# A decoder layer on eight cores: its opening, one low half on GpSimd, and its order of steps set anew

## The chip, the cores and the metric

The kernel runs as one program on all 8 cores of one Trainium2 chip. Every core computes 64 of the 512 tokens of the output and holds a window of 512 tokens (its own 64 last) for what must be seen of the past; no core talks to another. The metric is the device time of the slowest core in microseconds, lower is better. Engines are called PE (TensorE, matmul), DVE (VectorE), ACT (ScalarE), POOL (GpSimd) and SP (SyncE, which issues most transfers).

## The reference

One layer: a SwiGLU feed-forward at half weight, a mixer of two branches, a second SwiGLU, and a last RMSNorm.

```
x = x + 0.5 * swiglu_1(rms_norm(x))                       # D=1024, FF=2816
p = rms_norm(x) @ w_in                                    # z, xBC, dt, q, k, v, indexer, two gates
A = Mamba-2 branch: causal conv, SiLU, chunked scan over 4 groups of 8 heads, SiLU(z) gate, group RMSNorm
B = indexer scores -> 128 best keys per query -> softmax attention with ALiBi, 16 heads
x = x + (sigmoid(gs) * (A @ W_pA) + sigmoid(ga) * (B @ W_pB)) @ w_out
x = x + 0.5 * swiglu_2(rms_norm(x))
out = rms_norm(x)
```

All inputs and outputs are float32.

## The kernel before

**Panels.** All weights are laid out by the host as 240 panels of 128 x 1024 numbers (512 KB), in the order in which PE uses them. SP loads panel after panel into raw slots in SBUF (at first 4, in the end 25, as regions of memory come free), and waits before each load until the slot's last panel is done with.

**Split halves.** To multiply float32 numbers at PE's fast rate, each panel is split in two: ACT copies it to a rounded high half `wH` (L737, `split_hi`), DVE subtracts that from the raw panel to get the low half `wL` (L1002, `split_lo`), and activations are split alike (`aH`, `aL`). A product is then high x high, high x low and low x high. The ring of split slots is 4 deep, from the mixer on 5. A few low halves are made by POOL (L639, `low_half`, the table `POOL_LOW`). A panel in the set `WHOLE` is not split: PE multiplies it as plain float32 straight from its raw slot (L1410); it needs neither ACT nor DVE, and holds its raw slot until PE is done.

**Stages.** `up1` (44 panels, the gate and up products of the first feed-forward, lines L1382 to L1384 with the weights stationary and 512 tokens moving), `down1` (24), then the mixer, where steps of many kinds are interleaved: 24 window products `B`, `C`, `x` over 512 tokens, each with an evacuation and a convolution on DVE; own products (`own.*`, L1413 and L1414, 64 tokens stationary in both halves, 512 columns of weights moving, four panels to a unit, then a `turn` that folds and transposes); and small steps (scores, transposes, states, softmax). Then `att`, `ssm`, `out`, and the second feed-forward `up2`, `down2`, all of the own kind.

**Order.** One list of steps, `MIXER_ON` behind `STEPS`, is the order on every engine. Each engine walks it and does its share of each step. Three tables move work of ACT and DVE within it: `ACT_LATE` and `DVE_LATE` name behind which step a follow-up operation is issued, and `HOLD` names steps at which no panel is split. Engines work strictly in order, so an operation that waits holds up all behind it.

**Opening.** SP issues the input x in four transfers of 512 KB (two blocks of 128 rows each), with panel 0 behind the first, then panel 1 and on. PE first runs 28 multiplications of a constant (L1422, `WARM`), which nothing reads. Then it multiplies panel 0 (`up1.0`) block by block as x comes in, waiting on `alo_done` for each block, and after it panel 1 (`up1.1`), all 8 blocks in a row. Then comes a sum of squares (`sum.0`, L1434), and panel 2. DVE adds up the squares (L1135), waits for six small constants (`const_loaded`), makes the low half of panel 3, and takes the reciprocal of the norm (L1151). POOL issues the six constants' transfers (L602, L604) at the very start.

## Time and profile before

| | us |
|---|---|
| median of three runs (804.4 to 820.77) | 804.85 |
| the profiled execution, its own time | 806.38 |
| span of its slowest core, core 7 | 804.6 |
| spans of the other cores | 798.6 to 804.5 |

The profile is of one execution; its own time is 1.8 us more than the span of its slowest core, from the first to the last instruction. A page of the profile lists busy time per engine; further views list who waited for whom, instructions in order of time, stretches, transfers, and the chain of waits that ended last. A matmul row's duration runs on into the next one's, so the pace is read from starts, or from counts in a stretch.

### The profile page before, as it was taken

The numbers are of one execution on the slowest core, as the hardware profiler recorded it, in microseconds if no ns is written. First come the engines' busy times: TensorE is split into PE (matmuls) and PEld (weight loads), VectorE is DVE, ScalarE is ACT, GpSimd is POOL, SyncE is SP. The second block draws the span as 40 slices with busy tenths as digits, with TensorE's granted clock in tenths as the row PEclk, the third lists the DMA queues.
The fourth block names the chain that finished last, engine by engine and source line by source line (L and its number), as shares of the span: only waits on it lengthen the run. The fifth ranks groups of instructions, "written<-read, shape, count | busy, mean of one in ns | idle before, by whom it ended". The sixth has DMA issues, their size and how long they took to land.

```text
span 804.6 us, 9616 instructions; the slowest of 8 cores (798.6 to 804.6 us)
## 1 busy us (share of the span) xinstructions
PE 791.4 (98%) x3616; PEld 621.4 (77%) x3616; DVE 476.9 (59%) x620; ACT 393.7 (49%) x523; POOL 126.0 (16%) x139
## 2 busy tenths in 40 slices
PE   8999999999999999999999999999999999999997
PEld 6688888888888888888886777777788786677774
DVE  2843333333333243333498798898876777769982
ACT  3632223232332232222445465778767586578873
POOL 3122112221222100000240122140030022000000
PEclk8999999999999999999999999999999999999998
DMA  8332332223222322232363357544623789999990
GB/s 213 133 117 93 105 96 89 80 103 104 85 96 72 115 79 96 94 99 88 131 187 127 106 183 226 194 131 152 213 80 131 240 284 313 335 323 343 320 340 26
DMA packets 35806, 127.54 MB, mean 159 GB/s; under 512 B 4192, under 2 KB 4512, under 8 KB 35760
## 3 DMA queue, kind: packets, MB, share of 16 engines
q1 hardware_dynamic: 35424, 126.80, 48.1%
q8 instruction: 29, 0.48, 0.3%
q0 software_dynamic: 192, 0.11, 0.2%
q14 instruction: 17, 0.14, 0.1%
q10 hardware_dynamic: 144, 0.02, 0.0%
HBM read 126.64 MB, written 0.26 MB: 158 GB/s over the span
## 4 chain that ended last, share of the span: by engine, by line
PE 92%; DMA 4%; DVE 1%; ACT 1%; issue 1%; SPq 1%; DVEq 0%; ACTq 0%
PE bank L1382 21%; PE bank L1383 21%; PE bank L1384 21%; PE bank L1413 6%; PE bank L1414 6%; PE bank L1410 5%; DMA raw<-w 4%; PE bank L1504 3%; PE bank L1546 1%; PE bank L1571 1%; PE bank L1578 1%; PE bank L1566 1%; PE bank L1528 1%; PE bank L1523 1%; DVE sqacc L1135 1%
## 5 line engine op out<-in xcount | busy, mean ns | idle before, releaser
L1002 DVE TENSOR_TENSOR wL<-raw,wH 128x1024 fp32r<-128x1024 f32 (+1 forms) x207 | 255.7, 1258 | 190.4 <-ACT wH L737 189.1
L737 ACT ACTIVATE wH<-raw 128x1024 fp32r<-128x1024 f32 (+1 forms) x212 | 214.3, 1039 | 68.3 <-PE bank L1384 57.1
L1382 PE MATMUL bank<-aH,wH 128*128 128x512 f32 (+1 forms) x568 | 226.2, 398 | 3.3 <-DVE aL L1127 3.0
L1383 PE MATMUL bank<-aL,wH 128*128 128x512 f32 (+1 forms) x568 | 222.1, 391 | 0.0
L1384 PE MATMUL bank<-aH,wL 128*128 128x512 f32 (+1 forms) x568 | 222.1, 391 | 0.0
L1382 PEld LDWEIGHTS bank<-aH,wH 128*128 128x128 f32 x568 | 107.7, 190 | 32.2 <-DVE aL L1127 4.7
L1383 PEld LDWEIGHTS bank<-aL,wH 128*128 128x128 f32 x568 | 107.7, 190 | 25.1 <-issue 1.4
L1384 PEld LDWEIGHTS bank<-aH,wL 128*128 128x128 f32 x568 | 107.6, 189 | 24.7
L1382 PE MATMUL bank<-hH,wH 128*128 128x512 f32 x176 | 69.8, 396 | 0.0
L1384 PE MATMUL bank<-hH,wL 128*128 128x512 f32 x176 | 69.8, 396 | 0.0
L1383 PE MATMUL bank<-hL,wH 128*128 128x512 f32 x176 | 69.8, 396 | 0.0
L801 ACT ACTIVATE hH<-hid 128x512 fp32r<-128x512 f32 x22 | 13.9, 632 | 113.0 <-POOL hid L652 113.0
L1413 PE MATMUL bank<-wH,aS 128*128 128x512 f32 x152 | 67.4, 443 | 1.3 <-issue 1.3
L1414 PE MATMUL bank<-wL,aS 128*128 128x512 f32 x152 | 60.4, 398 | 0.0
L652 POOL TENSOR_TENSOR hid<-gate_a,up_s 128x512 f32<-128x512 f32 x22 | 28.4, 1292 | 185.7 <-DVE up_s L1008 160.1
L797 ACT ACTIVATE gate_a<-gate_s 128x512 f32<-128x512 f32 x22 | 13.9, 632 | 56.5 <-DVE gate_s L1008 56.5
L1383 PEld LDWEIGHTS bank<-hL,wH 128*128 128x128 f32 x176 | 33.1, 188 | 8.1
L1384 PEld LDWEIGHTS bank<-hH,wL 128*128 128x128 f32 x176 | 33.1, 188 | 8.1
L1382 PEld LDWEIGHTS bank<-hH,wH 128*128 128x128 f32 x176 | 33.1, 188 | 8.1
L1008 DVE TENSOR_TENSOR up_s<-bank,rstd 128x512 f32<-128x512 f32 x22 | 15.2, 691 | 40.0 <-PE bank L1384 40.0
L1413 PEld LDWEIGHTS bank<-wH,aS 128*128 128x128 f32 x152 | 28.8, 190 | 12.1 <-issue 6.9
L904 ACT ACTIVATE yc<-xp,convc 128x512 f32<-128x512 f32 x20 | 16.3, 814 | 44.1 <-DVE xp L1008 42.6
(268 smaller groups left out, 938.3 us busy)
## 6 DMA issues: line engine op xcount, KB each, us to landing
raw<-w SPq DMA_DIRECT2D x221, 512.0 KB, 5.7
raw<-w SPq DMA_DIRECT2D x16, 448.0 KB, 3.2
xT<-xT_in SPq DMA_DIRECT2D x4, 512.0 KB, 12.8
raw<-w SPq DMA_DIRECT2D x2, 444.0 KB, 3.3
raw<-w SPq DMA_DIRECT2D x1, 296.0 KB, 2.7
outT<-xsk SPq DMA_DIRECT2D x2, 128.0 KB, 1.8
convc<-convc POOLq DMA_DIRECT2D x1, 60.0 KB, 8.1
gains<-gains ACTq DMA_DIRECT2D x1, 16.0 KB, 6.0
```

The costliest lines, as they stand in the source:

```text
L652: gp.tensor_tensor(hid[:], gate_a[:], up_s[:], ALU.mult).then_inc(hid_done, 1)
L737: A(wH[SPLIT_OF[p]][:, 0:WIDTH[p]], raw[SLOT_OF[p]][:, 0:WIDTH[p]], ACT.Copy).then_inc(hi_done, 1)
L904: A(yc[n % 3][:], xp[n % 2][:, 3:], ACT.Identity, bias=convc[:, blk, 4:5], scale=convc[:, blk, 3:4])\
L1002: V.tensor_tensor(wL[SPLIT_OF[p]][:, 0:WIDTH[p]], raw[SLOT_OF[p]][:, 0:WIDTH[p]], wH[SPLIT_OF[p]][:, 0:WIDTH[p]].bitcast(F32), ALU.subtrac ...
L1008: return V.tensor_tensor(dst, out_of(step)[:, 0:cols.stop - cols.start], rstd[:, cols], ALU.mult)
L1382: mm(out, h, rh(b), start=first and b == 0, stop=False)
L1383: mm(out, h, rl_(b), start=False, stop=False)
L1384: ins = mm(out, l, rh(b), start=False, stop=last and b == blocks - 1)
L1410: ins = mm(out, halves[:, 2 * k + b].bitcast(F32), raw[SLOT_OF[p]][:, cols], start=k == 0 and b == 0, stop=k == k_last and b == 1)
L1413: mm(out, halves[:, 2 * k + b], wH[SPLIT_OF[p]][:, cols], start=k == 0 and b == 0, stop=False)
L1414: ins = mm(out, halves[:, 2 * k + b], wL[SPLIT_OF[p]][:, cols], start=False, stop=k == k_last and b == 1)
L1504: ins = mm(out[:, j * w_:(j + 1) * w_], tm[n % TM_RING][:, j * P:(j + 1) * P], fold, start=True, stop=True)
```

## The change

1. **The opening.** `OPEN = 2`: panels 0 and 1 are loaded and split in halves of four blocks, interleaved with x, and multiplied together: for each pair of x blocks, PE does panel 0's two blocks and then panel 1's. Order of transfers on SP: x block 0, panel 0 first half, x block 1, panel 1 first half, x blocks 2-3, x blocks 4-5, panel 0 second half, panel 1 second half, x blocks 6-7, then panel 2 and on. ACT and DVE split these halves between the blocks of x. `sum.0` moves behind `up1.2` on PE; `WARM` goes from 28 to 14.
2. **The constants.** POOL issues the six small transfers only when x has landed wholly.
3. **POOL.** `POOL_LOW` has one panel, `ssm.3.0`, instead of five; the four of them that are still split go to DVE, the fifth (`own.z0.3`) is now whole.
4. **Whole panels.** 25 instead of 28: in the mixer 8 as before, in `ssm` and `out` 7 instead of 9, in `up2` and `down2` 10 instead of 11.
5. **The order.** `MIXER_ON`, `HOLD`, `ACT_LATE`, `DVE_LATE` and `ROUNDS` are new tables; the steps and their amounts of work are the same. One round of the top-128 search moves from `x.3` to `x.7`.
6. Two waits on DVE of operations that DVE itself has issued before (`conv_done`, `h2lo_done`).

```diff
-WARM = 28
+WARM = 14
+OPEN = 2
...
 POOL_LOW = table("""
-own.q1.3:x.0 own.z0.3:x.3 own.ga0.0:C.1 own.ga0.1:x.4 own.ga1.0:x.6
+ssm.3.0:xtr.13
 """)
...
-            for k in range(4):
-                sp.dma_start(xT[:, 2 * k:2 * k + 2], x[:, 2 * k:2 * k + 2]).then_inc(x_loaded[k], 16)
-                if k == 0:
-                    load(0)
-            for p in range(1, N_PANELS):
+            for c in range(4):
+                half = slice(c // 2 * 4 * P, (c // 2 + 1) * 4 * P)
+                if c:
+                    sp.dma_start(xT[:, 2 * c:2 * c + 2], x[:, 2 * c:2 * c + 2]).then_inc(x_loaded[c + 1], 16)
+                for p in range(OPEN):
+                    if c == 0:
+                        sp.dma_start(xT[:, p], x[:, p]).then_inc(x_loaded[p], 16)
+                    if c % 2 == 0:
+                        sp.dma_start(raw[SLOT_OF[p]][:, half], w[p, :, half]).then_inc(first_loaded[OPEN * (c // 2) + p], 16)
+            for p in range(OPEN, N_PANELS):
                 load(p)
...
+            pool.wait_ge(x_loaded[4], 16)
+            for t, name in ((convc, "convc"), (normc, "normc"), (dskc, "dskc"), (pad, "pad")):
+                pool.dma_start(t[:], const[name]).then_inc(const_loaded, 16)
...
+            def opening(units):
+
+                for c in range(4):
+                    for p in range(OPEN):
+                        pe.wait_ge(first_lo, OPEN * (c // 2) + p + 1)
+                        for b in (2 * c, 2 * c + 1):
+                            pe.wait_ge(alo_done, b + 1)
+                            h, l = wH[SPLIT_OF[p]][:, b * P:(b + 1) * P], wL[SPLIT_OF[p]][:, b * P:(b + 1) * P]
+                            out = out_of(units[p])[:]
+                            mm(out, h, aH[:, b], start=b == 0, stop=False)
+                            mm(out, h, aL[:, b], start=False, stop=False)
+                            ins = mm(out, l, aH[:, b], start=False, stop=b == KD - 1)
+                        if c == 3:
+                            ins.then_inc(panel_done, 1)
...
+                    if n >= 2:
+                        dve.wait_ge(conv_done, n - 1)
```

PE at the opening, before: the constant's multiplications, then panel 0 (`wH_53`, `wL_57`); panel 1 is `wH_54`, `wL_58` and stands 24 rows further on.

```order
L1422 MATMUL bank<-ones 128x128 x28
L1382 MATMUL bank<-aH,wH_53 128x512
L1383 MATMUL bank<-aL,wH_53 128x512
L1384 MATMUL bank<-aH,wL_57 128x512
L1382 MATMUL bank<-aH,wH_53 128x512
L1383 MATMUL bank<-aL,wH_53 128x512
```

The same place after:

```order
L1461 MATMUL bank<-ones 128x128 x14
...
L1423 MATMUL bank<-aH,wH_53 128x512
L1424 MATMUL bank<-aL,wH_53 128x512
L1425 MATMUL bank<-aH,wL_57 128x512
L1423 MATMUL bank<-aH,wH_54 128x512
L1424 MATMUL bank<-aL,wH_54 128x512
L1425 MATMUL bank<-aH,wL_58 128x512
```

Six matmuls of panel 0 (two blocks of x) are now followed by six of panel 1, four times over, so that each pair of x blocks carries twelve matmuls instead of six.

POOL at the start, after (the six transfers stood behind `MEMSET sqacc` before):

```order
L636 MEMSET small 128x5
L640 DMA convc<-convc 128x120
L640 DMA normc<-normc 128x16
L640 DMA dskc<-dskc 128x16
L640 DMA pad<-pad 128x1
L642 DMA rowc<-dt_bias 128x32
L642 DMA rowc<-a_log 128x32
L667 TENSOR_TENSOR hid<-gate_a,up_s 128x512
```

They are now the last thing ahead of the first feed-forward, and wait for x.

PE between `out` and `up2`, before: the last `out` panel (`wH_56`), then the two `oturn` steps (`fold`), then `up2` (operand `aS_154`).

```order
L1413 MATMUL bank<-wH_56,mS 128x512
L1414 MATMUL bank<-wL_60,mS 128x512
L1504 MATMUL bank<-fold_68,tm_125 128x64 x4
L1504 MATMUL bank<-fold_68,tm_124 128x64 x4
L1413 MATMUL bank<-wH_109,aS_154 128x512
L1414 MATMUL bank<-wL_110,aS_154 128x512
```

The same place after:

```order
L1551 MATMUL bank<-fold_68,tm_125 128x64 x4
L1449 MATMUL bank<-raw_160,mS 128x512 x2
L1452 MATMUL bank<-wH_54,aS_154 128x512
L1453 MATMUL bank<-wL_58,aS_154 128x512
L1551 MATMUL bank<-fold_68,tm_124 128x64 x4
L1449 MATMUL bank<-raw_176,aS_154 128x512 x2
```

The last `out` panel, now whole, stands behind the first `oturn`, and the first `up2` panel ahead of the second.

## Rows read from the trace of the kernel before

**Rows 1.** The page, part 1: busy us, share of span, instructions.

```profile
PE 791.4 (98%) x3616; PEld 621.4 (77%) x3616; DVE 476.9 (59%) x620; ACT 393.7 (49%) x523; POOL 126.0 (16%) x139
```

**Rows 2.** Waits of PE: us in total, times, longest.

```profile
PE bank L1382 <- DVE aL L1127: 3.0, 1, 3.0
PE bank L1413 <- issue: 1.3, 1, 1.3
```

**Rows 3.** PE in order of time, opening: start, us, what, idle before.

```profile
14.87 0.79 PE L1382 MATMUL bank<-aH,wH 128*128 128x512 f32 x1 [2.98 <-DVE aL L1127]
...
29.40 1.10 PE L1434 MATMUL bank<-sqacc,ones 128*128 128x512 f32 x2 [0.87 <-DVE sqacc L1135]
29.93 0.80 PE L1382 MATMUL bank<-aH,wH 128*128 128x512 f32 x1
```

**Rows 4.** Stretches of the opening: busy (x) per engine, PEclk, DMA share, GB/s.

```profile
13.60:17.00 3.40, 2.13 (x5) 1.75 (x6) 1.55 (x3) 1.93 (x4) 0.00 (x0) 0.55 0.93 239
17.00:20.40 3.40, 3.40 (x8) 1.90 (x7) 1.91 (x3) 1.83 (x4) 0.00 (x0) 0.50 0.85 314
```

**Rows 5.** Longer stretches, columns PE, PEld, DVE, ACT, POOL, clock, DMA, GB/s.

```profile
100.00:150.00 50.00, 50.00 (x215) 40.21 (x214) 18.80 (x18) 14.84 (x20) 11.82 (x10) 1.00 0.27 87
450.00:500.00 50.00, 50.00 (x228) 37.96 (x227) 44.35 (x77) 28.17 (x35) 14.81 (x11) 1.00 0.47 154
700.00:750.00 50.00, 48.66 (x218) 36.26 (x217) 41.20 (x48) 40.22 (x55) 0.00 (x0) 0.97 1.00 332
750.00:780.00 30.00, 29.76 (x134) 22.12 (x133) 27.82 (x32) 25.69 (x35) 0.00 (x0) 1.00 0.98 326
```

**Rows 6.** ACT in order of time, opening.

```profile
19.02 1.33 ACT L818 ACTIVATE aH<-xT,gains 128x512 fp32r<-128x512 f32 x2 [1.57 <-DMA xT<-xT_in]
...
21.55 1.06 ACT L737 ACTIVATE wH<-raw 128x1024 fp32r<-128x1024 f32 x1 [0.22 <-DMA raw<-w]
22.52 4.26 ACT L823 ACTIVATE xsq<-xT 128x512 f32<-128x512 f32 x8
```

**Rows 7.** DVE in order of time, opening.

```profile
19.77 1.41 DVE L1127 SCALAR_TENSOR_TENSOR aL<-xT,gains,aH 128x512 fp32r<-128x512 f32 x2 [1.49 <-ACT aH L818]
...
24.58 4.67 DVE L1135 TENSOR_TENSOR sqacc<-xsq,sqacc 128x512 f32<-128x512 f32 x6
```

**Rows 8.** POOL in order of time, first and last of the six constants.

```profile
1.43 0.74 POOL L602 DMA_DIRECT2D convc<-convc  x1
...
4.28 0.56 POOL L604 DMA_DIRECT2D rowc<-a_log  x1
```

**Rows 9.** Transfers from 0 to 30 us: KB each, median us to landing.

```profile
convc<-convc POOLq DMA_DIRECT2D x1, 60.0 KB, 8.1
...
rowc<-a_log POOLq DMA_DIRECT2D x1, 16.0 KB, 11.3
```

**Rows 10.** The chain of waits from 740 us: start, us, what.

```profile
742.78 0.23 PE bank L1414
743.02 1.72 PE bank L1410 x4
...
767.88 18.99 DMA raw<-w
786.89 1.07 ACT wH L737
787.98 1.22 DVE wL L1002
...
792.37 0.23 PE bank L1413
```

**Rows 11.** Line L639: POOL's low halves, ns min/median/max.

```profile
L639 POOL TENSOR_TENSOR wL<-raw,wH x5: 2357/2390/2402, 453.7 to 531.4; 128x1024 fp32r<-128x1024 f32 x5
```

**Rows 12.** DVE in order of time, a low half beside POOL's first.

```profile
456.60 1.61 DVE L1002 TENSOR_TENSOR wL<-raw,wH 128x1024 fp32r<-128x1024 f32 x1
```

**Rows 13.** PE in order of time, the first `up2` panel.

```profile
710.21 0.70 PE L1413 MATMUL bank<-wH,aS 128*128 128x512 f32 x1 [1.34 <-issue]
```

More of the change, by code:

```diff
@@ L219 @@
     _slots.rotate(-1)
-HI_COUNT = [sum(not whole(q) for q in range(_n + 1)) for _n in range(N_PANELS)]
+HI_COUNT = [sum(not whole(q) for q in range(OPEN, _n + 1)) for _n in range(N_PANELS)]
 POOL_LOW = table("""
-own.q1.3:x.0 own.z0.3:x.3 own.ga0.0:C.1 own.ga0.1:x.4 own.ga1.0:x.6
+ssm.3.0:xtr.13
 """)
@@ L227 @@
 POOL_LOWS = {PANEL[s] for s in POOL_LOW}
-DVE_COUNT = [sum(not whole(q) and q not in POOL_LOWS for q in range(_n + 1)) for _n in range(N_PANELS)]
+DVE_COUNT = [sum(not whole(q) and q not in POOL_LOWS for q in range(OPEN, _n + 1)) for _n in range(N_PANELS)]
 POOL_COUNT = [sum(q in POOL_LOWS for q in range(_n + 1)) for _n in range(N_PANELS)]
@@ L307 @@
-logit.5:cb.2 logit.6:logit.7 logit.7:xtr.9 low.0:own.z3.1 low.1:x.13 low.2:att.3.1 low.3:ssm.4.1
+C.0:own.q0.2 C.1:turn.q1 C.2:xtr.7 C.3:ptr.7 conv.0:turn.qi conv.1:turn.q0 conv.2:btr.0 conv.3:own.z0.0
+conv.4:own.z0.2 conv.5:own.z1.0 conv.6:own.ga0.0 conv.7:own.ga0.3 conv.8:turn.ga0 conv.9:logit.1
+conv.10:own.ga1.1 conv.11:state.1 conv.12:y.1 conv.13:xtr.8 conv.14:logit.7 conv.15:own.gs1.2 conv.16:att.0.1
+conv.17:btr.3 conv.18:xtr.12 conv.19:att.3.1 gss.0:ptr.0 gss.1:logit.6 gss.2:att.2.0 gss.3:gss.3 hid.0:up2.2.1
@@ L308 @@
+hid.1:up2.3.0 hid.2:up2.4.2 hid.3:up2.6.0 hid.4:up2.6.3 hid.5:up2.8.1 hid.6:up2.8.2 hid.7:down2.6.1
+hid.8:up2.10.2 hid.9:up2.10.2 hid.10:down2.10.0 logit.0:logit.1 logit.1:C.2 logit.2:own.ga1.3 logit.3:x.9
+logit.4:own.z3.3 logit.5:gss.1 logit.6:own.gs0.2 logit.7:own.gs1.0 low.0:own.z3.1 low.1:pv.1 low.2:ssm.2.0
+low.3:ssm.3.1
 """)
@@ L1371, in enter, with window @@
                         pe.wait_ge(s, count)
-            def window(step, rh, rl_, blocks, n=T, first=True, last=True, ready=False):
+            def window(step, rh, rl_, blocks, n=T, first=True, last=True):
                 p, out = PANEL[step], out_of(step)[:, 0:n]
@@ L1428, in _ @@
                 enter(step)
-                if kind == "up1":
-                    window(step, lambda b: aH[:, b], lambda b: aL[:, b], KD, ready=k == 0)
+                if kind == "up1" and k == 0:
+                    opening([("up1", p) for p in range(OPEN)])
+                elif kind == "up1" and k >= OPEN:
+                    window(step, lambda b: aH[:, b], lambda b: aL[:, b], KD)
+                    if k == 2:
+                        pe.wait_ge(const_made, 2)
+                        pe.wait_ge(sqacc_done, KD)
+                        mm(out_of(("sum", 0))[:], ones[:], sqacc[:], start=True, stop=True).then_inc(aux_done, 1)
+                elif step == ("sum", 0):
+                    continue
                 elif kind == "sum" and k < 3:
-                    pe.wait_ge(const_made, 2)
                     pe.wait_ge(sqacc_done, KD * (k + 1))
```

164 lines of the change are left out of this document (85 added, 79 removed).

## The prediction

> **What bounds the kernel now.** I read the page's busy shares first: PE is busy 98% of the span, DVE 59%, ACT 49% [rows 1]. So only three things can move the time: matmul work that PE no longer has, idle time of PE that goes, and idle time that comes. The list of PE's waits names little: 3.0 us once for the low half of x, 1.3 us once as "issue" ahead of an own product [rows 2]. PE's pace comes from a quiet stretch: 215 matmuls in 50 us at full clock, 0.233 us each [rows 5], so 5.6 us for a panel of 24. In the opening the order of time shows what that list hides. PE stands still until 14.87 us, then eight matmuls take 3.40 us, 0.425 us each, at a granted clock of 0.50 (1.2 of 2.4 GHz) [rows 3, 4]. Panel 0 takes its blocks as they come in, panel 1 follows whole, and panel 2 starts at 29.93 us [rows 3]. That is the place to look first. The second is DVE in the mixer: 44.35 of 50 us busy [rows 5], with 4 more low halves to make. The third is the end: from 700 us the transfers' share is 1.00 and 0.98 [rows 5], DVE is busy 27.82 of 30 us, and the chain of waits passes through one transfer that took 18.99 us from issue to landing [rows 10]: loads wait in the queue, so the queue itself is at its limit.
>
> **The opening.** Before: panel 3 starts 5.6 us behind panel 2, at 35.5 us. After, step by step for the same core. The last x transfer is the fifth of 512 KB before and is used at 19.0 us; panel 2, the seventh, at 21.5 us [rows 6]; so a transfer takes about 1.25 us, and in sixth place, behind both panels, x is there at 20.3. ACT's two high halves take 1.33 us [rows 6]: 21.6. DVE's last low half ends 0.75 us behind (the pair takes 1.41 [rows 7]): 22.4. By then PE lacks only nine matmuls, the last block of panel 0 and both of panel 1: 9 x 0.233 = 2.1, so both panels are done at 24.5. Panel 2 landed at 21.5, is split by ACT in 1.06 us (22.7) and by DVE in 1.22 [rows 6, 10] (23.9): in time; its product runs from 24.5 to 30.1. Meanwhile ACT squares x in 4.26 us, DVE adds seven times 0.78 us (4.67 for six [rows 7]) until 29.4 and makes panel 3's low half until 30.6; the sum of squares takes PE 0.53 us (29.40 to 29.93 [rows 3]). Panel 3 starts at 30.7 instead of 35.5: **-4.8 us**. The first feed-forward behind it keeps PE busy 50.00 of 50 us [rows 5] with ACT and DVE under 40%, so the gain is carried on.
>
> Fourteen fewer multiplications of a constant cost nothing on the path: x is what PE waits for. Their cover is the clock, below. Moving the six constants has two sides. They no longer run among x's transfers: a gain between nothing and one transfer, 1.25 us. But DVE waits for them at 29.4, ahead of panel 3's low half, with all its later work behind it. POOL issues them from 20.3 on, the last 2.85 us later [rows 8], 23.2. The same transfers took 8.1 to 11.3 us to land [rows 9], which would be 31.3 to 34.5: 1.9 to 5.1 us late; but they did that behind x, with the transfers' share at 0.93 [rows 4], and at 6.2 us they are in time. I take 0.7 us of lateness and 0.7 us of gain, together nothing; the ends, -1.25 and +5.1, go to the range.
>
> **The mixer.** Four low halves go from POOL (2.39 us each [rows 11]) to DVE (1.22 us): +4.9 us of DVE work; one POOL half becomes a whole panel and one whole panel a split one, so PE's work stays. DVE idled 5.65 us of 50 [rows 5], some 17 us in the 150 us at hand, and four to five panels are split ahead, so the load fits in sum, though an engine at 92% in strict order will be late somewhere. Bounds for PE: the whole 4.9 us, and below, a gain of 2.0 us, if each of five POOL halves had slowed DVE as the first one did (1.61 against 1.22 us [rows 12, 10]). I take **+1.0 us**, near the low end, since the idle time is three times the load.
>
> By the Trainium skill, "SBUF — State Buffer", section "Who interferes with whom", a VectorE operation with two SBUF inputs and a GpSimd operation that reads SBUF shut each other out until the first ends. By that rule each of the five could have held DVE up to 2.39 us, and moving them would make the mixer term about -2 instead of +1; the trace bears out only 0.39 us at the one in rows 12, and the rule speaks against the new POOL half at `xtr.13`, which stands among DVE's low halves.
>
> That POOL half costs at most 2.4 us of DVE's time at a place where the panel is not wanted for many steps: nothing. The round of the search moved by six steps is DVE work of the same amount: nothing. The two added waits are for operations that DVE issued earlier itself: nothing.
>
> **The end.** A whole panel's matmuls take 1.72 us, a split one's 4 x 0.233 = 0.93 [rows 10]: 0.79 us less for each of three, -2.4. Before `up2` PE idles 1.34 us while the first half of its input is being made [rows 13]; now the last `out` panel, a whole one, stands in that gap, so its extra 0.79 is hidden too: -3.2 in all for PE. `sturn` and `out.0.0` change places, but what is then waited for is the same input: nothing. Against this stand the transfers. The chain shows ACT splitting a panel the moment it lands (786.89), DVE ready at 789.2, and PE taking it at 792.37 [rows 10]: 3.2 us of margin, so PE can gain just that against the queue. DVE and ACT get three more panels to split, 3 x 1.22 = 3.7 us, where DVE has 2.2 us idle in 30 [rows 5]. Bounds: 0 and -3.2; I take **-2.5**, near the far end, as the margin allows it.
>
> **Sum.** The profiled execution took 806.4, 1.5 us over the median shown. 806.4 - 4.8 + 1.0 - 2.5 = 800.1; less 1.5, against the median: **798.5 us**. A measurement here tells about 2% from no change, 16 us, so this is a gain inside it.
>
> **The rivals.**
> - *All goes through* (8%): x comes 1.25 us sooner with the constants in time, DVE is never late (1.0), the end has its full 3.2 (0.7 more): 2.95 us less, 795.5.
> - *The constants hold DVE up* (10%): the last lands after 11.3 us as before, 5.1 us late, and the opening gains nothing: 803.6. For it: DVE waits for all six ahead of panel 3. Against: the queue is less full by then.
> - *The clock stays low* (8%). With the constant's run halved, PE stands idle between it and x, and again between pairs of blocks. The trace shows that such gaps cost: after the stand until 14.87 the stretches from 13.6 to 20.4 have 0.55 and 0.50 [rows 3, 4]. Three more stretches like these, at 1.7 us of lost work each, are 5.1 us: 803.6. By the Trainium skill, "TensorE: Matmul & The Clock Gate", Part 1, the array starts at half rate, only activity lifts that, and idling brings it back; the rule speaks against `WARM = 14`. Against it stands that the twelve matmuls per pair of blocks leave PE less idle than six did, and that while x is awaited a slow PE loses nothing.
> - *The transfers set the end* (10%): the last panel lands no earlier relative to the mixer, whatever PE saves: the end term is 0, 801.0.
> - *Slower: DVE becomes the bound* (8%). Its place is 450 to 575 us and again 725 to 775. If its idle time is all waiting that cannot be used, each of 4 + 3 added low halves is paid by PE: 8.5 us, with no gain at the end: 806.4 - 4.8 + 8.5 - 1.5 = 808.6. It decides once DVE is busy in every slice of the mixer and PE waits for `wL` more than 5 us in all. The 27.82 of 30 us speaks for it, the panels split ahead against it.
>
> That the change does not do what it says can be excluded: the new order shows two panels in turn and one POOL half.
>
> **How the numbers follow.** The forecast has 56%, its own range 796 to 801.5. All of it, the good end and the first three rivals lie between 794.8 and 804.2, the ends left for a bit more on either side; outside are the DVE rival and some mixtures of two, 15% or less. Faster by over 2% (under 788.8) would need twice the gain that I can find, slower by over 2% (over 820.9) twice the worst case: 0.02 each, and 0.96 within.
>
> **What would show it.** Right: `up1.2` starts on PE near 24.5 us and panel 3 near 31; the list of PE's waits has no `wL` over 2 us; whole matmuls are 25 x 2; DVE's busy time grows by about 9 us; the idle time ahead of `up2` falls under 0.8 us; the last stage from the first `up2` panel to the last `down2` panel is shorter by 1 to 3 us. Wrong: a wait of DVE for the constants at 29 us; a granted clock near 0.5 after 22 us; PE waiting for `wL` or for `raw` behind 700 us; a span of 450 to 650 us in which PE is under 98%.

## The result and the profile after

The changed kernel takes **797.46 us** (median of four runs, 796.83 to 798.0), the kernel before beside it 804.62. The ratio is 0.9916 with a 95% interval of 0.9903 to 0.9929, so about 7 us are gone: a gain, and one that lies inside the 2% that count here as no change. The profiled execution took 797.14 us, its slowest core 795.4 (before: 804.6). Comparisons of times leave out executions in which one die ran at a lower clock, and mean core spans leave out that die alone.

The page of the changed kernel, its head and part 1:

```profile
span 795.4 us, 9605 instructions; the slowest of 8 cores (791.3 to 795.4 us)
...
PE 782.5 (98%) x3588; PEld 614.4 (77%) x3588; DVE 482.8 (61%) x629; ACT 397.9 (50%) x529; POOL 119.1 (15%) x135
```

Against [rows 1], PE has 8.9 us less busy time, DVE 5.9 more. The low halves alone grew by 9.2 us (212 in the general line and four of half width in the opening take 264.9 us, 207 took 255.7). Against that the 40 multiplications and additions of the convolution take 30.6 us instead of 33.8: fewer of them now fall beside an operation of GpSimd.

**The opening.** PE, core 7, in order of time, columns as in [rows 3]:

```profile
8.11 0.50 PE L1423 MATMUL bank<-aH,wH 128*128 128x512 f32 x1 [2.26 <-DVE wL L1152]
...
10.78 0.75 PE L1423 MATMUL bank<-aH,wH 128*128 128x512 f32 x1 [1.71 <-DVE aL L1148]
...
12.80 0.80 PE L1423 MATMUL bank<-aH,wH 128*128 128x512 f32 x1 [0.42 <-DVE wL L1152]
13.40 0.63 PE L1424 MATMUL bank<-aL,wH 128*128 128x512 f32 x1
13.82 0.63 PE L1425 MATMUL bank<-aH,wL 128*128 128x512 f32 x1
...
24.71 0.39 PE L1425 MATMUL bank<-aH,wL 128*128 128x512 f32 x1
```

From 12.80 us on PE stands still no more, and the last matmul of the two panels starts at 24.71. (On the other cores, too, it doesn't stand still again behind 14 us.) But look at the distance of the rows behind 12.80: 0.43 us and not 0.233. It stays so until 17.7 us. ACT in the same stretch, to be set beside [rows 6]:

```profile
16.57 1.33 ACT L835 ACTIVATE aH<-xT,gains 128x512 fp32r<-128x512 f32 x2 [0.17 <-DMA xT<-xT_in]
...
19.46 4.26 ACT L841 ACTIVATE xsq<-xT 128x512 f32<-128x512 f32 x8
```

The last block of x was used at 16.57 us, where it was 19.02 before, although both panels' transfers now stand ahead of it. So x was there, and PE had the work and did it slowly: on this core the opening was no longer bound by data but by a slow PE.

DVE, to be set beside [rows 7]:

```profile
21.52 4.67 DVE L1158 TENSOR_TENSOR sqacc<-xsq,sqacc 128x512 f32<-128x512 f32 x6
26.11 2.35 DVE L1020 TENSOR_TENSOR wL<-raw,wH 128x1024 fp32r<-128x1024 f32 x2
```

Between the sum of squares and panel 3's low half there is no idle time in brackets: the constants were in time. The view of the transfers from 0 to 30 us, beside [rows 9], says by how much:

```profile
convc<-convc POOLq DMA_DIRECT2D x1, 60.0 KB, 3.2
...
rowc<-a_log POOLq DMA_DIRECT2D x1, 16.0 KB, 5.6
```

The last was issued at 19.7 us and landed at 25.3, 0.8 us before DVE came to wait for it.

**The rest, by stretches.** Columns as in [rows 5]:

```profile
450.00:500.00 50.00, 49.56 (x222) 36.90 (x221) 45.12 (x68) 25.88 (x33) 8.45 (x7) 1.00 0.55 175
500.00:550.00 50.00, 50.00 (x259) 40.15 (x258) 47.74 (x71) 37.19 (x48) 8.80 (x9) 1.00 0.44 141
700.00:750.00 50.00, 49.77 (x232) 36.71 (x231) 42.88 (x51) 42.93 (x60) 0.00 (x0) 1.00 1.00 331
750.00:780.00 30.00, 29.61 (x138) 22.61 (x138) 25.46 (x31) 23.70 (x34) 0.00 (x0) 1.00 0.96 327
```

DVE is busy 47.74 of 50 us behind 500 us, and PE does not mind. Ahead of `up2` the idle time of [rows 13] is down to this:

```profile
702.97 0.47 PE L1452 MATMUL bank<-wH,aS 128*128 128x512 f32 x1 [0.23 <-issue]
```

To see where the time went on all cores I took from each trace the times at which steps end (PE's semaphore events) and when the last panel landed, as means over the eight cores. The first column is the time at which `up1.2` ends, the next three are lengths of stretches; "landed" is the last panel's landing counted from the end of `x.15`. These five come from one execution each. "span" is the mean span of a core over all executions, by the same rule as above (standard error 0.1 to 0.25), with that of the kernel before beside it where it was run together. Kernels of one group ran on one chip.

```
                      up1.2   sum.1 to  x.15 to  up2.0.0 to  landed   span (before)
                      ends at x.15      up2.0.0  down2.10.1
before                34.3    266.1     47.7     82.2        123.0    801.3, one execution
changed               29.3    266.1     44.7     82.0        121.5    793.7
-- together:
e1_opening_only       30.4    266.1     47.6     83.1        123.8    798.3 (802.1)
e3_warm28             29.2    266.8     44.7     83.9        124.0    796.2
e4_const_early        30.9    266.4     44.7     83.8        123.7    797.5
-- together:
e5_tables_only        34.8    266.6     44.7     83.2        123.5    799.7 (802.0)
e6_changed_again      29.4    266.5     44.7     83.6        123.8    796.3
e7_evac_first         29.4    266.2     44.7     83.6        123.6    796.4
e8_pool_five          29.4    265.5     44.7     84.0        124.1    795.8
-- together:
e9_combined           28.4    265.5     44.7     82.4        122.0    793.0 (800.7)
e10_less_transfer     29.7    266.7     44.7     82.0        121.4    794.4
e11_turn_order        29.3    266.4     46.5     81.2        121.6    794.6
-- together:
e12_changed_beside    29.8    265.8     44.7     82.0        121.7    794.3 (800.6)
e13_combined_beside   28.3    265.5     44.7     83.2        123.3    793.2
```

So of the 7.7 us between the two profiled executions (mean core spans of 801.3 and 793.6) the opening gave 4.2 (at the end of `up1.3`, 39.9 to 35.8; the rest of the 5.0 is the sum of squares, which now stands behind `up1.2`), the mixer nothing, the stretch between the mixer and `up2` 3.0 (0.85 of it is `oturn.1`, which now stands behind `up2.0.0`), the last stage 0.1 and the tail 0.3.

One thing these means hide. Behind the 1.34 us of idle time of [rows 13], core 7 of the kernel before lost its clock. The row has PE busy, granted clock, DMA share and GB/s:

```profile
710.00:714.00 4.00, 3.79 (x7) 0.57 1.00 342
```

The same happened on core 1, and on no other core, though all eight stood still there for 1.34 us. From `x.15` to `up2.5.0` these two took 1.6 to 1.7 us more than the rest, which is 0.4 in the mean over the cores. Two cores of `e1_opening_only` and two of `e11_turn_order`, the other profiled kernels with the old order at this place, show it too; none of the 88 cores of the eleven traces with the new order does.

### The profile page after: what moved, and what is told of

Same layout as the page of the kernel before. It is cut to its first block, busy times and chain, and to the rows that moved or that the text cites. A ratio compares the mean times of both kernels' runs of the same rounds, so it can differ in the third digit from the quotient of the medians.

```text
span 795.4 us, 9605 instructions; the slowest of 8 cores (791.3 to 795.4 us)
## 1 busy us (share of the span) xinstructions
PE 782.5 (98%) x3588; PEld 614.4 (77%) x3588; DVE 482.8 (61%) x629; ACT 397.9 (50%) x529; POOL 119.1 (15%) x135
## 4 chain that ended last, share of the span: by engine, by line
PE 88%; DVE 5%; DMA 4%; ACT 1%; issue 1%; SPq 0%; DVEq 0%; ACTq 0%
PE bank L1406 21%; PE bank L1407 21%; PE bank L1408 21%; PE bank L1452 4%; DMA raw<-w 4%; PE bank L1449 4%; PE bank L1453 4%; DVE wL L1020 4%; PE bank L1551 2%; PE bank L1593 1%; PE bank L1625 1%; PE bank L1613 1%; PE bank L1618 1%; PE bank L1575 1%; PE bank L1570 1%
## 5 line engine op out<-in xcount | busy, mean ns | idle before, releaser
L1020 DVE TENSOR_TENSOR wL<-raw,wH 128x1024 fp32r<-128x1024 f32 (+2 forms) x212 | 262.1, 1261 | 186.9 <-ACT wH L752 185.9
L752 ACT ACTIVATE wH<-raw 128x1024 fp32r<-128x1024 f32 (+2 forms) x213 | 215.3, 1038 | 74.9 <-PE bank L1408 61.5
L1406 PE MATMUL bank<-aH,wH 128*128 128x512 f32 (+1 forms) x552 | 218.1, 395 | 0.2 <-DVE wL L1020 0.2
L1407 PE MATMUL bank<-aL,wH 128*128 128x512 f32 (+1 forms) x552 | 214.8, 389 | 0.0
L1408 PE MATMUL bank<-aH,wL 128*128 128x512 f32 (+1 forms) x552 | 214.8, 389 | 0.0
L1406 PEld LDWEIGHTS bank<-aH,wH 128*128 128x128 f32 x552 | 104.1, 189 | 26.7 <-issue 3.6
L1407 PEld LDWEIGHTS bank<-aL,wH 128*128 128x128 f32 x552 | 104.1, 189 | 24.6 <-issue 1.4
L1408 PEld LDWEIGHTS bank<-aH,wL 128*128 128x128 f32 x552 | 104.1, 189 | 23.8
L1452 PE MATMUL bank<-wH,aS 128*128 128x512 f32 x152 | 64.3, 423 | 0.2 <-issue 0.2
```

The source lines that it names most:

```text
L752: A(wH[SPLIT_OF[p]][:, 0:WIDTH[p]], raw[SLOT_OF[p]][:, 0:WIDTH[p]], ACT.Copy).then_inc(hi_done, 1)
L1020: V.tensor_tensor(wL[SPLIT_OF[p]][:, 0:WIDTH[p]], raw[SLOT_OF[p]][:, 0:WIDTH[p]], wH[SPLIT_OF[p]][:, 0:WIDTH[p]].bitcast(F32), ALU.subtrac ...
L1406: mm(out, h, rh(b), start=first and b == 0, stop=False)
L1407: mm(out, h, rl_(b), start=False, stop=False)
L1408: ins = mm(out, l, rh(b), start=False, stop=last and b == blocks - 1)
L1452: mm(out, halves[:, 2 * k + b], wH[SPLIT_OF[p]][:, cols], start=k == 0 and b == 0, stop=False)
```

## The experiments

**Theory.** Opening and tables add up; in the opening the clock took back part of what the earlier x gave; in the mixer DVE has time for the added halves except at one place; the end is carried as far as the queue of transfers lets it. **Rivals** stand with each run.

### The two parts alone

`e1_opening_only` is the changed program with all seven old tables, of which two short ones stand here for all:

```
-ROUNDS = [0, 0, 2, 1, 2, 1, 1, 2, 2, 1, 2, 2, 0, 0, 0, 0, 0, 0, 0, 0, 0, 0, 0, 0]
+ROUNDS = [0, 0, 2, 1, 2, 2, 1, 2, 2, 1, 2, 1, 0, 0, 0, 0, 0, 0, 0, 0, 0, 0, 0, 0]
...
-ssm.3.0:xtr.13
+own.q1.3:x.0 own.z0.3:x.3 own.ga0.0:C.1 own.ga0.1:x.4 own.ga1.0:x.6
```

> The changed program with the old tables of order, late steps, whole panels and GpSimd halves: only the opening is new. Theory (the opening is worth what core 7's trace shows, 4.5 us at the second sum, and is carried to the end): 804.6 - 4.5 = 800.1 us, a ratio of 0.994 to 0.995 to the kernel before; the second sum ends near 393 us on core 7. Rival 1 (the transfer queue at the end gives back what exceeds its 3.2 us of margin): 804.6 - 3.2 = 801.4. Rival 2 (nearly all of the 7.2 us comes from the opening, on the cores that the clock does not hold up, and the tables do nothing): 797.5 to 798.5.

Measured: mean core span 3.8 us less than the kernel before, a ratio of 0.995. (The ratio of the comparison, 0.9983 with 0.9944 to 1.0021, is too wide to tell.) That lies midway between the theory's 4.5 and rival 1's 3.2, and the stretches show rival 1 at work: `up1.3` ends 3.1 us sooner than in the kernel before, and the last stage takes 83.1 us instead of 82.2, with PE waiting longer at `uturn.9` on three cores. Rival 2 falls.

`e5_tables_only` is the kernel before with the new tables, and the two waits that they need. (A first form, `e2_tables_only`, lacked them and has no time: in the new order DVE would write a buffer of the convolution again without being held behind its own last read of it.)

```
+                    if n >= 2:
+                        dve.wait_ge(conv_done, n - 1)
...
+                    if u >= 2:
+                        dve.wait_ge(h2lo_done, u - 1)
```

> The kernel before with the new tables (order, late steps, whole panels, the one GpSimd half) and the two waits that DVE's new order needs; the opening is the old one. Theory (mean over the cores of the two traces: mixer 266.1 to 266.0 us, the stretch from x.15 to the first up2 panel 47.7 to 44.7, the rest as it was): 3.0 us less, ratio 0.9963, x.15 to up2.0.0 near 44.7, second sum to x.15 within 0.3 of 266.1. Rival 1 (the mixer pays the 1.0 us of the prediction for its four added low halves): ratio 0.9975. Rival 2 (the queue of transfers, full from 625 us on, takes the saving back in the last stage, since here nothing starts it earlier): the stretch up2.0.0 to down2.10.1 grows from 82 to over 84 us and the ratio is 0.998 to 1.000.

Measured: ratio 0.9952 (0.9918 to 0.9985), mean core span 2.3 us less for the theory's 3.0. The interval holds the theory's ratio and that of rival 1, so the stretches must tell. `x.15` to `up2.0.0` is 44.7 us as expected. The mixer takes 266.6, 0.5 us too much: `state.0` takes 3.6 us on the mean of the cores instead of 2.6, which is explained below. The last stage takes 83.2, between the theory's 82 and the 84 of rival 2. The changed kernel beside it gained 5.7: the parts, 2.3 here and 3.8 on another chip, add up to 6.1.

### The opening: clock and constants

```
-WARM = 14
+WARM = 28
```

> The changed kernel with the constant's warm run at its old length (WARM = 28, end near 10 us instead of 5.8). Theory (in the changed opening core 7 is held up by its clock, at 0.50 from 10.85 to 17.68 us, since the array stood still before and between the first blocks; blocks that pile up behind a longer run are then done without a pause at full clock): 48 matmuls of 0.233 us behind 10.2 us, 21.4 us, or whatever the last block of x allows, about 22; both panels are done 2 to 3 us earlier on core 7 and the time is 795 to 796, ratio 0.988 to 0.989. Rival 1 (the work that waits for the longer run is simply done later and the clock falls as before): 797.5 to 799.5, ratio 0.991 to 0.994. Rival 2 (the opening is bound by x's arrival on the other cores): the slowest core then gains under 1 us, 796.5 to 797.5.

Measured: ratio 0.9924 (0.9906 to 0.9941), which misses the theory's 0.988 to 0.989: the mixer and the last stage took 0.7 and 1.9 us more than in the first trace. The opening has to be compared by itself, with `e1_opening_only`, run together with it and with the same opening but for this line: `up1.2` ends at 29.2 instead of 30.4 us, 1.1 less. Not all of that is the clock's, as x landed at 17.5 us in the one and at 18.2 in the other; `e6_changed_again`, on another chip, has x at 17.5, the short run, and `up1.2` at 29.4. Later kernels show it more clearly: with the longer run `e9_combined` ends `up1.2` 0.9 and 1.3 us sooner than the two beside it, with x landing within 0.1 us, and `e13_combined_beside` 1.5 sooner than `e12_changed_beside`, with x 0.4 sooner. Here is core 7 of the changed kernel (`e12_changed_beside`), of all its cores the one that is longest at half clock, in stretches of 6 us; the columns are PE busy, granted clock, DMA share, GB/s:

```profile
6.00:12.00 6.00, 2.09 (x8) 0.71 0.92 229
12.00:18.00 6.00, 5.38 (x12) 0.50 0.86 331
18.00:24.00 6.00, 6.00 (x25) 0.93 0.71 236
```

and the same core with the longer warm run (`e13_combined_beside`):

```profile
6.00:12.00 6.00, 6.00 (x44) 1.00 0.91 228
12.00:18.00 6.00, 4.98 (x22) 1.00 0.96 341
18.00:24.00 6.00, 6.00 (x27) 1.00 0.90 267
```

With the short run PE is busy 2.09 of 6 us and then gets 1.2 GHz (0.50): twelve matmuls in 6 us where the other does 22 in 5. So it has more work left when x is complete. Counted over the eight cores, the opening holds 34 to 41 us at half clock in three traces of the changed kernel, 10 in `e3_warm28`, 3.4 and 0 in the two of the combined kernel. Half of the 34 to 41, 2 to 2.6 us a core, is the most that the low clock can cost. By the Trainium skill, "TensorE: Matmul & The Clock Gate", Part 1, idling brings the array back to half rate and only activity lifts it; these six rows agree with that rule.

```
             gp.memset(sqacc[:], 0.0).then_inc(sqacc_done, 1)
+            for t, name in ((convc, "convc"), (normc, "normc"), (dskc, "dskc"), (pad, "pad")):
+                pool.dma_start(t[:], const[name]).then_inc(const_loaded, 16)
...
-            pool.wait_ge(x_loaded[4], 16)
-            for t, name in ((convc, "convc"), (normc, "normc"), (dskc, "dskc"), (pad, "pad")):
-                pool.dma_start(t[:], const[name]).then_inc(const_loaded, 16)
```

> The changed kernel with GpSimd's six constant transfers issued at the start again, among x's. Theory (their packets delayed x: it landed at 16.6 us with them moved and 19.0 with them at the start, though two more panels' transfers stand ahead of it now): the last x block lands at 18.5 to 20 instead of 16.6; on core 7, where the clock already holds the two panels up until 24.9, little changes; on the others they end up to 1.5 us later: 797.5 to 798.5, ratio 0.991 to 0.9925. Rival 1 (the constants do not matter to x, the transfers simply run faster than the 1.25 us each that was reckoned): x still lands near 16.6 and the time is 797.0 to 797.5. Rival 2 (moving them is most of the opening's gain): 800 or more.

Measured: ratio 0.9939 (0.9922 to 0.9956); the theory's 0.991 to 0.9925 is at its lower end, rival 2's 800 us, 0.9943, inside. The last x transfer landed at 19.5 us, mean of the cores, where it was 18.2 and 17.5 in the two kernels beside it. ACT on core 7:

```profile
20.59 1.34 ACT L833 ACTIVATE aH<-xT,gains 128x512 fp32r<-128x512 f32 x2 [0.55 <-DMA xT<-xT_in]
```

`up1.2` ends 0.5 us later than in `e1_opening_only`, which differs in the opening by this alone. That is less than x is late, since on six cores PE still has work queued when x's last low half is ready; cores 0 and 2 do stand still for it, 1.45 and 0.75 us. The mechanism of the theory is shown, rival 1 falls. Rival 2 falls by the stretches and not by the time: with the constants back among x's transfers `up1.2` ends at 30.9 us, where the kernel before has 34.3.

### The mixer: one place

```
-ssm.3.0:xtr.13
+own.q1.3:x.0 own.z0.1:x.3 own.ga0.0:C.1 own.ga0.1:x.4 own.ga1.0:x.6 ssm.3.0:xtr.13
```

> The changed kernel with five of the mixer's low halves on GpSimd again (own.q1.3, own.z0.1, own.ga0.0, own.ga0.1, own.ga1.0), beside the one at xtr.13. Theory (DVE's idle time in the mixer covers the halves whoever makes them; that is why the prediction's +1.0 did not come): second sum to x.15 within 0.3 us of 266.05, DVE's busy time 6 us less, time within 0.5 us of the changed kernel. Rival 1 (DVE pays for its four more halves but that is offset by something else in the order): the mixer gets 1 us shorter, 265. Rival 2 (GpSimd's halves hold DVE up by the time that both work, 0.4 to 2.4 us each): mixer 267 to 270.

Measured: ratio 0.9898 (0.9855 to 0.994), 0.5 us less mean core span than the changed kernel beside it (standard error 0.25). Its mixer takes 265.5 us on every core. That of the changed kernel takes 265.5 to 267.7, and all of the difference is one step, `state.0`: 2.6 us on an unhindered core, up to 4.7 on others. The clearest case is core 7 of `e3_warm28`, with 6.5. DVE in order of time:

```profile
492.31 1.22 DVE L1020 TENSOR_TENSOR wL<-raw,wH 128x1024 fp32r<-128x1024 f32 x1 [2.69 <-ACT wH L752]
493.45 0.28 DVE L1026 TENSOR_TENSOR cp<-bank,rstd 128x128 f32<-128x128 f32 x1
...
498.66 0.68 DVE L1276 TENSOR_TENSOR xw<-bank,wt 128x512 f32<-128x512 f32 x1
```

ACT ahead of it, and PE behind it:

```profile
491.22 1.06 ACT L752 ACTIVATE wH<-raw 128x1024 fp32r<-128x1024 f32 x1 [2.86 <-DMA raw<-w]
```

```profile
499.49 4.51 PE L1593 MATMUL bank<-xw,Btok 128*128 128x512 f32 x6 [1.96 <-DVE xw L1276]
```

This reads from left to right through three engines: the transfer of panel 103 (`own.ga0.0`) landed at 491.2; ACT split it; DVE stood 2.69 us in front of its low half, and with it all that is queued behind, down to `xw`; PE waited 1.96 us for `xw` (and a granted clock of 0.50 behind that pause made its six matmuls last 4.51). The low half itself was wanted ten microseconds later. On GpSimd, where it was before and is again in `e8_pool_five`, it holds nobody up: `state.0` takes 2.6 us on all cores. So neither "theory" nor rival 1 is quite right: four of the five halves cost nothing, one costs 0 to 2 us, by its place and not by its work.

The same run shows what GpSimd does to DVE. DVE and GpSimd, core 0:

```profile
457.99 2.48 POOL L654 TENSOR_TENSOR wL<-raw,wH 128x1024 fp32r<-128x1024 f32 x1 [31.91 <-ACT wH L752]
```

```profile
458.83 2.73 DVE L1020 TENSOR_TENSOR wL<-raw,wH 128x1024 fp32r<-128x1024 f32 x1 [0.61 <-ACT wH L752]
```

DVE's half started 0.84 us behind GpSimd's and took 2.73 instead of 1.23 us: it ended at 461.56, 1.1 us behind GpSimd's end at 460.47, as if it had done nearly all of its work from there on. By the Trainium skill, "SBUF — State Buffer", "Who interferes with whom", the two shut each other out until the first ends; the trace agrees. It agrees in [rows 12] as well, but not by the pair that is named there. GpSimd's first low half, from 453.73 us, lasted 2.39 and was over at 456.12, before DVE's began at 456.60. What ran beside that one was another operation of GpSimd:

```profile
456.07 1.05 POOL L688 TENSOR_TENSOR au<-a_t,upper 128x512 f32<-128x512 f32 x1
```

DVE's half ended at 458.21, again 1.1 us behind the end of GpSimd's, at 457.12. During the first four of GpSimd's five low halves DVE worked on the top-128 search and on small operations, at their usual lengths (0.68 and 0.70 us); only beside the fifth, at 531.41, was an operation stretched, one of the convolution (1.95 us instead of 0.75). PE felt none of this.

### Between the mixer and up2

```
-sturn.1 out.1.0 out.0.1 out.1.1 out.2.0 out.3.0 out.2.1 oturn.0 out.3.1 up2.0.0 oturn.1 up2.0.1 up2.1.0 up2.1.1
+sturn.1 out.1.0 out.0.1 out.1.1 out.2.0 out.3.0 out.2.1 out.3.1 oturn.0 oturn.1 up2.0.0 up2.0.1 up2.1.0 up2.1.1
```

> The changed kernel with the old order at the turn to up2: out.3.1, oturn.0, oturn.1, up2.0.0 instead of oturn.0, out.3.1, up2.0.0, oturn.1. All else, the whole panels too, as changed. Theory (of the 3.0 us between x.15 and up2.0.0 some 1.5 come from covering PE's idle time while the input of up2 is made, the rest from two fewer whole panels): x.15 to the end of up2.0.0 takes 44.7 + 0.8 (oturn.1 now ahead of it) + 1.3 to 1.6 = 46.8 to 47.1 us and up2.0.0 to the next panels 0.8 less, 1.3 to 1.6 us slower in sum than the changed kernel; mean core span 797.6 to 797.9. Rival 1 (the fewer whole panels and other places give all of it): under 0.3 us slower. Rival 2 (the queue of transfers at the end hides the idle time, as PE waits less there instead): idle time back, but uturn.9 and uturn.10 wait less and the total is under 0.5 us slower.

Measured: ratio 0.992 (0.9906 to 0.9933). `x.15` to `up2.0.0` takes 46.5 us, the part behind it up to `up2.5.0` 0.75 less than changed. On cores with no other wait, `x.15` to `down2.10.1` takes 127.3 instead of 126.6 us: 0.7 slower, half of what the theory had. On cores 4 and 5 it takes 128.9, as the clock fell there behind the idle time, like on two cores of the kernel before; with them the mean is 1.0 slower. Against the changed kernel of the next group 0.3 is left in the mean core span. `up2.0.0` takes 1.2 us more than its matmuls need here, 1.6 before and 0.5 in the changed kernel. A comparison of all steps from `x.15` to `down2.10.1` on such cores (core 5 before, core 4 changed; 129.0 and 126.6 us) accounts for the rest: three whole panels fewer -2.4; idle time ahead of `up2.0.0` -1.1; `sturn.1` 2.08 to 0.86 us with 0.41 more at `out.0.0`, -0.8; `uturn.9` -0.5; against it `gss.3` +0.9, `state.3` +0.35, `out.3.0` and `out.2.1` +0.45, and +0.75 at `down2.1.0`, `up2.5.0`, `up2.5.1` and `up2.6.0`.

### The end: the queue of transfers

In the table of held steps:

```
-up2.10.3 up2.2.0 up2.2.1 up2.2.3 up2.4.0 up2.6.0 up2.6.1 up2.7.0 up2.8.0 up2.8.1 up2.8.2 up2.9.0 up2.9.2 uturn.0
+up2.10.3 up2.2.0 up2.2.1 up2.2.3 up2.4.0 up2.6.0 up2.6.1 up2.7.0 up2.8.0 up2.8.1 up2.8.2 up2.9.0 up2.9.2 up2.9.3 uturn.0
```

> The changed kernel with up2.9.3 added to the held steps: ACT moves that product out of its bank first and splits the next landed panel behind it, one exchange of two instructions. Theory (on cores where the transfers land late, ACT sits in order behind a panel that has not landed, and uturn.9 waits 0.9 to 2.5 us for the copy behind it): these waits go, 1 to 2 us less on such cores, slowest core 0.5 to 1.5 us less than the changed kernel beside it. Rival 1 (the transfers bound the end anyway, so PE waits for the panels a few steps later instead): within 0.3 us of the changed kernel, with the wait turned up at up2.10.x or down2.9.x. Rival 2 (no late transfers on this chip): the same as the changed kernel.

Measured: ratio 0.9888 (0.9849 to 0.9927), both medians 801.0 us, the mean core spans 796.4 and 796.3: the same. In `e6_changed_again`, core 4, ACT and then PE:

```profile
770.25 1.06 ACT L752 ACTIVATE wH<-raw 128x1024 fp32r<-128x1024 f32 x1 [1.13 <-DMA raw<-w]
771.21 0.26 ACT L996 ACTIVATE Dn<-bank 128x128 f32<-128x128 f32 x1
771.54 1.06 ACT L752 ACTIVATE wH<-raw 128x1024 fp32r<-128x1024 f32 x1
772.50 0.67 ACT L806 ACTIVATE tm<-bank,rstd 128x512 f32<-128x512 f32 x1
```

```profile
773.32 1.08 PE L1551 MATMUL bank<-fold,tm 128*128 128x64 f32 x8 [2.16 <-ACT tm L806]
```

The copy at 772.50 is ready to go long before, but stands behind splits that wait for their transfers. With the step held that wait is gone on six cores and under 0.8 us on the other two, but on four cores one of 1.3 to 1.8 us stands at the next turn, here on core 2 of `e7_evac_first`:

```profile
780.33 1.08 PE L1551 MATMUL bank<-fold,tm 128*128 128x64 f32 x8 [1.77 <-ACT tm L806]
```

That is rival 1. `e6_changed_again`, the changed kernel unaltered, tells why:

> The changed kernel itself, unaltered, on the chip that these experiments run on, as the measure for the others. Expected as measured first, ratio 0.9916. If on this chip the last transfers land later against PE than on the first one (as in the runs of the changed kernel with a longer warm run and with early constants: last panel 782.6 and 783.5 us instead of 779.3, mean over cores), it is 0.992 to 0.994, with waits ahead of uturn.9 of 1 to 2.5 us on some cores. If instead those two edits themselves cost the time, it is 0.9905 to 0.992 with no such waits.

Measured: ratio 0.992 (0.9889 to 0.9951), waits at `uturn.9` on five of eight cores. The last panel lands 123.8 us behind `x.15`, where it was 121.5 in the first trace. Panel 165 landed 5.2 us behind `x.15` (4.5 in the first trace), and from there on a panel took 1.60 us (1.58). The same kernel, 1.5 us more in the last stage: PE waits for panels that land late. It goes by the group of runs more than by the kernel: in the first two groups of the table the last panel lands 123.5 to 124.1 us behind `x.15`, in the other two 121.4 to 122.0, but for the last trace.

To take load off the queue, eight panels were loaded by half. The kernel leaves the other half of each out and multiplies what is left in the buffer, so it no longer computes the layer:

```
+HALVED = [p for p in range(150, N_PANELS) if BEFORE[p] is not None][:8]
...
-                sp.dma_start(raw[SLOT_OF[p]][:, 0:WIDTH[p]], w[p, :, 0:WIDTH[p]]).then_inc(raw_ready[SLOT_OF[p]], 16)
+                n = WIDTH[p] // 2 if p in HALVED else WIDTH[p]
+                sp.dma_start(raw[SLOT_OF[p]][:, 0:n], w[p, :, 0:n]).then_inc(raw_ready[SLOT_OF[p]], 16)
```

> The changed kernel with half of each of eight panels (151 to 153, 159 to 162, 171) not loaded, 2 MB or four panels' transfers less at the start of the stretch in which the queue is full; what PE, ACT and DVE do is unaltered (they work on stale data there). Theory (the queue bounds the end on this chip): the last panel lands 5 to 6.4 us sooner, the waits at uturn.9, uturn.10 and down2.10.0 go, up2.0.0 to down2.10.1 takes 81.5 to 82 us on every core instead of 82.8 to 85, mean core span 1.5 to 3 us less, ratio 0.988 to 0.990. Rival 1 (the waits are ACT's and DVE's own order, not the transfers): the last panel lands sooner but the waits stay, same time as the changed kernel. Rival 2 (PE's own work bounds the end and the few waits are on cores that do not set the time): 0 to 0.8 us less.

Measured: ratio 0.992 (0.9907 to 0.9934), no wait at `uturn`, and the last stage 82.0 us on every core, but the mean core span, 794.4, is no better than that of the changed kernel in the next group (794.3). The last panel landed 121.4 us behind `x.15`, where `e11_turn_order` has 121.6, and not 5 to 6.4 us sooner. The landings tell why: panel 162 landed 3.0 us sooner than in `e11_turn_order` (655.1 and 658.1), but 163 only 1.2 (658.9 and 660.1), since its buffer is freed in the course of `x.15`, which is no earlier. And these runs fell on a chip without late landings. It shows that transfers saved ahead of that release bring the later ones little; it doesn't show the queue as the bound.

### The pieces together

```
-WARM = 14
+WARM = 28
...
-ssm.3.0:xtr.13
+own.ga0.0:C.1 own.ga0.1:x.4 ssm.3.0:xtr.13
```

and `up2.9.3` and `up2.10.2` among the held steps.

> The changed kernel with three edits of the order: own.ga0.0 and own.ga0.1 split low by GpSimd (so that a late transfer doesn't hold up DVE ahead of state.0), up2.9.3 and up2.10.2 held (so that ACT copies a finished product out ahead of splitting a panel that has not landed, for uturn.9 and uturn.10), and the warm run at 28. Theory: state.0 takes 2.6 us on all cores (0.6 to 2.1 of wait gone on most), uturn.9 and uturn.10 under 1.5 us; 1.5 to 2 us less than the changed kernel, mean core span near 794.5 where the kernel before has 802.0, ratio 0.990. Rival 1 (the queue of transfers bounds the end: whatever the mixer gives is taken at the last panels): state.0 as above but the waits move to the panels behind uturn.10, mean core span 795.5 to 796. Rival 2 (holding the splits makes wL late at up2.10.x or down2.8.x): 796.5 or more.

Measured: ratio 0.9901 (0.9888 to 0.9915), mean core span 793.0; `state.0` at 2.6 us on all cores. Then, run beside the changed kernel:

> The changed kernel, unaltered, to stand beside the combined one on the same chip: a ratio of 0.991 to 0.993 to the kernel before; state.0 between 2.6 and 4.7 us over the cores; waits at uturn.9 and uturn.10 only if the last panel lands later than 123 us behind x.15.

> The combined kernel again (two GpSimd halves, two held steps, the longer warm run), now beside the changed one. Theory (its gain lies at state.0 and, where transfers are late, at uturn.9 and uturn.10): mean core span 0.7 to 1 us less than the changed kernel on a chip whose last panel lands in time, 1.5 to 2 us less on one where it lands late. Rival (a late queue cannot be mended by ACT's order; what goes at uturn.9 comes back at the last panels): 0.7 to 1 us on either chip, with waits at down2.9 to down2.10 in place of those at uturn.

Measured: 798.0 us, ratio 0.9912 (0.9898 to 0.9927), and 796.44 us, ratio 0.9896 (0.988 to 0.9912); mean core spans 794.3 and 793.2, 1.05 us apart with a standard error of about 0.2. The combined kernel is the fastest of all, by a little. The stages say more than the sum. It reaches `up1.2` 1.5 us sooner and the end of `x.15` 1.7 sooner (656.3 and 658.1). But the last panel lands at 779.6 us in the one and 779.8 in the other, and at `down2.10.1` 0.5 us of the 1.7 are left. Nearly half of the loss is core 2's, where the last panel landed 5.9 us later than in the changed kernel. On core 4 `x.15` ends 3.0 us sooner (656.2 and 659.2), the last panel lands 1.6 sooner (780.2 and 781.8). DVE on core 4 of the combined kernel:

```profile
778.80 1.23 DVE L1020 TENSOR_TENSOR wL<-raw,wH 128x1024 fp32r<-128x1024 f32 x1 [2.21 <-ACT wH L752]
```

ACT ahead of it waited 2.38 us for the transfer, and PE 0.56 behind it, at `down2.9.1`. This is the rival's case: PE comes earlier by more than the panels do. But it is one trace of each. In `e9_combined`, the same program on another chip, the last panel lands at 778.4 us, 1.5 and 1.9 sooner than in the two kernels beside it, and PE waits at most 0.2 us at `uturn.8` to `uturn.10`. The queue was not varied here, so that it is the bound rests on these landings and on the waits for transfers in the rows; it isn't shown.

## Why the prediction came out as it did

The forecast was 798.5 us, measured were 797.46, within its own range. The sum is nearly right because errors of both signs met in it. Step by step:

- **x's landing: wrong.** "In sixth place, x is there at 20.3": it was used at 16.57. Core 7 was the latest core before; on the mean of the cores x landed at 16.8 us before and 17.0 after. So the transfer more that now stands ahead of x cost 0.2 and not 1.25 us, as the constants are gone from its way: that is worth 1.3 to 2 us against the two kernels run beside `e4_const_early`, more than the 1.25 that I had as the far bound of their gain.
- **The removed warm run: wrong.** "Fourteen fewer multiplications of a constant cost nothing on the path: x is what PE waits for." PE did not wait for x: 27 and not nine matmuls were left when its last low half was ready at 18.75 us, ((24.94 - 18.75) / 0.233), since at 0.50 it had fallen behind. The cost, 0.9 to 1.5 us in the kernels of one group, is the rival "the clock stays low" at a quarter of its 5.1 us. "While x is awaited a slow PE loses nothing" holds only as long as it has nothing queued.
- **Both panels at 24.5 us:** 24.94 measured on core 7. The two errors cancel, 3.7 us of x against the slow PE, and that is luck. On the mean of the cores the opening gave 4.2, on core 7 4.5 us, for 4.8.
- **The constants at DVE: right.** No lateness; 5.6 us to land, inside the 6.2 allowed.
- **The mixer: +1.0 predicted, 0 measured, in two parts.** Some 0.6 us less on cores that wait for nothing (265.5 for 266.1), which no one step explains; and 0.5 us on the mean at `state.0`. "An engine in strict order will be late somewhere" was right as a mechanism, but it is not DVE's load that makes it late: a transfer does, through the low half that DVE had taken over from GpSimd. The low bound of -2 us rested on a misreading: [rows 12] is no low half of GpSimd beside one of DVE (above), and of the five only one held DVE up, by 1.2 us. The rule of the Trainium skill, "SBUF — State Buffer", "Who interferes with whom", was named with a term of -2; the trace bears it out for DVE (above), but with five halves on GpSimd and with one the mixer takes the same 265.5 us on cores that wait for nothing, since DVE had the time.
- **The end: -2.5 predicted; -2.4 measured on cores with no other wait, -3.1 on the mean, -4.2 on core 7.** The size is right, its parts partly. The sum has no term for the half clock behind the idle time ahead of `up2`, though [rows 13] shows it in a first matmul of 0.70 us where 0.47 is usual: it was worth 1.6 us on core 7, the slowest, and 0.4 on the mean. Three whole panels at 0.79 are as predicted, the covered idle time gave 1.1 for 0.8. "`sturn` and `out.0.0` change places: nothing" was wrong, it gave 0.8. What the bounds called DVE's three more splits has a place: a row of twenty split panels, `down2.0.1` to `up2.6.3`, in which DVE's lead over PE shrinks from 3.2 to 0.2 us, as a low half takes it 1.22 us and PE needs 0.93, and four steps take 1.08 to 1.15 us; with it `gss.3` and others are late, 2.5 us in all. The sign that I gave, "the last stage is shorter by 1 to 3 us", failed (82.2 and 82.0): `oturn.1` moved into it, and the idle time was won ahead of it.
- **The margin of the transfers: right in the first trace, not in all.** 3.2 us let PE gain what it did. Where the transfers run later against PE, 1.5 us of it are taken back, and in `e13_combined_beside` most of a further gain. The rival "the transfers set the end" is half true. Why they run later in some runs stays open.
- **Execution and median.** The profiled execution before stood 1.5 to 1.8 us above its median, the one after 0.3 below, so the traces differ by 9.2 us and the medians by 7.2. Setting the sum against the median was right.

Of the signs: whole matmuls 50, no clock near 0.5 behind 22 us, idle time ahead of `up2` 0.23. One wait for `wL` is over 2 us, at 8.11, and costs nothing by itself. DVE's busy time grew by 5.9 and not 9: the low halves gave 9.2 as reckoned, the shorter convolution took back 3.2.

## What to carry to other kernels

When a wait for data is shortened, ask whether the engine behind it can keep pace with the data: look at the granted clock and count what is left in its queue when the last piece is there. An operation that waits for a transfer belongs on an engine whose queue has nothing urgent behind it; its busy time is the lesser cost. A short stand of the engine can cost more than its own length, if the clock falls behind it, and it does so on some cores only: look at each core's clock, the slowest core's first. And where a load queue is at a share of 1.00, a gain can be given back once the margin is used up; so compare the absolute time of the last landing, not only the waits, on all cores and in more than one trace.

## What the runs showed of the hardware

- Six constant transfers of 108 KB in all, issued by GpSimd among x's 2 MB, made x land at 19.5 us instead of 18.2 and 17.5, and took 8.1 to 11.3 us to land [rows 9]; issued behind x they took 3.2 to 5.6.
- Idle time of PE can cost twice, and doesn't always: 1.96 us of waiting at `state.0` (core 7 of `e3_warm28`) was followed by a granted clock of 0.50, and the step took 3.9 us more than its 2.6; 1.89 us at the same place on core 2 of `e6_changed_again` left the clock at 1.00, and 1.34 us ahead of `up2` brought it down on two cores of eight.
- A two-input operation of DVE that began while one of GpSimd ran ended 1.1 us behind GpSimd's end, in both cases looked at (458.21 and 457.12, 461.56 and 460.47), where it takes 1.22 us alone.
- The same kernel's last panel landed 121.5, 121.7 and 123.8 us behind the same step in three traces, the last two on different chips. Such a difference is as large as the effects studied here, so variants have to be run together.
